# Turning attention weights through VectorE and DMA instead of TensorE in a two-mixer layer

### Which function is being tuned?

```python
h = rmsnorm(x, pre_g)
p = jnp.einsum('btd,de->bte', h, w_in)            # w_in 1024 x 3328
aq, ak, av, ag, bq, bk, bv, bg = split_projection(p)
# A: 8 heads (2 key heads) of 64, chunks of 64 queries see 128 keys, learned sinks, ALiBi
ya = sliding_window_sink_attention(aq, ak, av, sinks) * jax.nn.silu(ag)
#   s = q k / 8 - slope * dist;  p = softmax([s, sink])[..., :-1];  o = p v
# B: 4 heads, two softmax maps each, chunk-causal over blocks of 128 queries
yb = differential_attention(bq, bk, bv, lam, lambda_init, subln_g) * jax.nn.silu(bg)
#   attn = softmax(s0) - lam * softmax(s1);  o = rmsnorm(attn v) * (1 - lambda_init)
y = jnp.einsum('bte,ed->btd', jnp.concatenate([ya, yb], axis=-1), w_out)
return x + rmsnorm(y, post_g)
```

### What does the change do?

The A steps' weights are turned as B's are: VectorE turns 32x32 blocks of one step's 128x1024 weights, one DMA stores them to DRAM, and four read them back; all five are issued by SyncE's queue for A, while B's four reads stay with GpSimd. TensorE's 64 transposes and ScalarE's 16 copies of them go. The values' product comes three slots after the scores, with four buffers of weights instead of two. VectorE turns a step's weights first in the next slot, before that slot's bias instructions; the sums, their inverse and GpSimd's scaling are made once for two chunks, and within the step's own slot. The copy of A's result from PSUM moves from VectorE to ScalarE. The pieces are dealt anew within the slots of the heads: the A slots have 44 instead of 46, and the third head 39 instead of 37. B's finish comes one slot later, and two of the splits of w_out come later.

```diff
--- before.py
+++ after.py
@@ -85,17 +85,17 @@
 B_UNITS = B_HEADS * TILES
 
 
-PIECES_BESIDE = ([9, 6, 3, 3, 3, 3, 3, 6] + [6, 6, 4, 4, 4, 3, 3, 6] + [6, 6, 4, 4, 4, 4, 4, 5]
-                 + [7, 6, 6, 6, 6, 5, 5, 5]
+PIECES_BESIDE = ([8, 6, 3, 4, 3, 3, 3, 6] + [5, 5, 4, 4, 4, 4, 4, 6] + [5, 6, 4, 4, 4, 5, 5, 6]
+                 + [6, 6, 6, 6, 5, 5, 5, 5]
                  + [4, 6, 6, 6, 5, 6, 5, 5] + [8, 4, 3, 2])
 
-PIECES_AHEAD = {8: 1, 16: 1, 36: 1, 37: 1}
-MORE_AHEAD = {31}
+PIECES_AHEAD = {8: 2, 16: 1, 36: 1, 37: 1}
+VALUES_BEHIND = 3
 OUT_EVERY = 2
 AFTER_VALUES = 1
 MIX_AFTER = [1, 1, 2, 2, 3, 3, 3, 4]
 OUT_ORDER = [7, 6, 2, 0, 1, 3, 4, 5]
-ENDING = [None, "b_back", "b_root", "b_spread_out", "b_spread_in", "b_finish"]
+ENDING = [None, "b_back", "b_root", "b_spread_out", "b_spread_in", None, "b_finish"]
 
 
 def slope_a(h):
@@ -145,12 +145,8 @@
     order = [("b", u) for u in range(3 * TILES)] + [("a", p) for p in range(STEPS_A)]
     order += [("b", u) for u in range(3 * TILES, B_UNITS)]
     place = {unit: n for n, unit in enumerate(order)}
-    turns, due = {}, {}
-    for unit, n in place.items():
-        if unit[0] == "a":
-            turns[n + 1] = unit[1]
-        else:
-            due[n + 2] = unit[1]
+    due = {n + 2: unit[1] for unit, n in place.items() if unit[0] == "b"}
+    a_due = {n + VALUES_BEHIND: unit[1] for unit, n in place.items() if unit[0] == "a"}
 
     def values(u):
@@ -177,77 +173,64 @@
     for slot in range(len(order) + 4):
         kind, now = order[slot] if slot < len(order) else (None, None)
         count = PIECES_BESIDE[slot]
-        last = order[slot - 1] if 0 < slot <= len(order) else (None, None)
-        if last[0] == "a" and ("a_weights", 2 * last[1] + 1) not in steps:
-            steps.append(("a_weights", 2 * last[1] + 1))
         if kind != "a":
             vector_parts("gate")
         ahead = PIECES_AHEAD.get(slot, 0)
         take(ahead)
         count -= ahead
-        turning = turns.get(slot)
-        if turning is not None:
-            steps.append(("a_transpose", 2 * turning))
         if kind == "b" and now % TILES == TILES - 1:
             for later_n, half in held:
                 store(later_n, half)
             held.clear()
             vector_parts("store_low")
-        scored = (f"{kind}_scores", now) in steps
-        if kind and not scored:
+        turning = ("a", slot - 1 - 3 * TILES)
+        if turning in place:
+            steps += [("a_turn", turning[1]), ("a_return", turning[1])]
+        if slot in a_due:
+            steps.append(("a_values", a_due[slot]))
+        if kind:
             steps.append((f"{kind}_scores", now))
         if (kind, now) == ("b", B_UNITS - 1):
             steps += [("load_out", 0), ("load_out", 1)]
         elif (kind, now) == ("b", 3 * TILES + 2):
             steps.append(("load_out", 2))
-        vector_parts()
-        if turning is not None:
-            alone = 1 + scored
-            take(alone)
-            count -= alone
-            if kind == "a":
-                steps.append(("a_exp", 2 * now))
-            else:
-                steps.append(("b_exp", now))
-            steps.append(("a_transpose", 2 * turning + 1))
+        if kind == "a":
+            steps += [("a_bias", 2 * now), ("a_bias", 2 * now + 1), ("a_exp", 2 * now)]
+            vector_parts()
+            if slot in a_due:
+                steps.append(("a_out", a_due[slot]))
+            take(1)
             if slot in due:
                 values(due[slot])
-            beside = 2 + (slot in MORE_AHEAD)
-            take(beside)
-            count -= beside
-            if kind == "a":
-                steps += [("a_exp", 2 * now + 1), ("a_weights", 2 * now), ("a_scale", 2 * now)]
-            else:
-                steps += [("b_mix", now), ("b_turn", now), ("b_return", now)]
-            steps.append(("a_values", turning))
-            if kind == "a" and now + 1 < STEPS_A:
-                steps += [("a_weights", 2 * now + 1), ("a_scores", now + 1)]
-        else:
-            if kind == "b":
-                steps.append(("b_exp", now))
-                ahead = min(MIX_AFTER[now % TILES], count - AFTER_VALUES)
-                take(ahead)
-                count -= ahead
-                steps += [("b_mix", now), ("b_turn", now), ("b_return", now)]
-            if slot in due:
-                ahead = 1 if kind == "a" else max(0, count - AFTER_VALUES)
-                take(ahead)
-                count -= ahead
-                values(due[slot])
-            if kind == "a":
-                take(1)
-                count -= 1
-                steps += [("a_exp", 2 * now), ("a_exp", 2 * now + 1), ("a_weights", 2 * now), ("a_scale", 2 * now)]
-        if kind == "a":
-            steps.append(("a_scale", 2 * now + 1))
-        if kind == "a":
+            steps.append(("a_exp", 2 * now + 1))
+            take(2)
+            count -= 3
+            vector_parts()
             end_heads()
+            take(count // 2)
+            vector_parts()
+            steps += [("a_weights", now), ("a_scale", now)]
+            take(count - count // 2)
+            continue
+        vector_parts()
+        if kind == "b":
+            steps.append(("b_exp", now))
+            if slot in a_due:
+                steps.append(("a_out", a_due[slot]))
+            ahead = min(MIX_AFTER[now % TILES], count - AFTER_VALUES)
+            take(ahead)
+            count -= ahead
+            steps += [("b_mix", now), ("b_turn", now), ("b_return", now)]
+        if slot in due:
+            ahead = max(0, count - AFTER_VALUES)
+            take(ahead)
+            count -= ahead
+            values(due[slot])
         take(1)
         count -= 1
-        if kind != "a":
-            vector_parts("store_low")
-            end_heads()
-        if slot >= len(order) + 2:
+        vector_parts("store_low")
+        end_heads()
+        if slot == len(order) + 2:
             steps += [("split_out", outs.pop(0)), ("split_out", outs.pop(0))]
         take(max(0, count))
     last = (NU - 1) * 2 * PIECES
@@ -299,8 +282,8 @@
 
     weights_0 = [place(f"weights_0{n}", at, [P, SEQ]) for n, at in enumerate((140.25, 144.25, 152.25))]
     weights_1 = place("weights_1", 148.25, [P, SEQ])
-    a_weights = [place("a_weights0", 148.25, [P, 2, A_PAIRS, P]), place("a_weights1", 144.25, [P, 2, A_PAIRS, P])]
-    a_weightsT = place("a_weightsT", 152.25, [P, 2, A_PAIRS, P])
+    a_weights = [place(f"a_weights{n}", at, [P, SEQ]) for n, at in enumerate((148.25, 144.25, 152.25, 140.25))]
+    weights_24 = place("weights_24", 156.25, [P, SEQ])
 
     q_places = [164.25, 168.25, 172.25, 176.25, 156.25, 160.25]
     q_stack = [[place(f"q_stack{h}{m}", q_places[b], [P, SEQ], F32R) for m, b in enumerate(pair)]
...
@@ -488,9 +472,29 @@
 
         return 1024 * (c // 2 % 2) + 512 * (j // 2) + 2 * P * (c % 2) + P * (j % 2)
 
-    def a_weights_of(c):
-
-        return a_weights[c // 2 % 2][:, c % 2]
+    def a_block(p, c, j):
+
+
+        return a_weights[p % 4][:, :].rearrange("p (g b x) -> p b g x", g=4, x=GROUP)[:, A_PAIRS * (c % 2) + j]
+
+    def grouped(columns):
+
+        return columns.rearrange("p (g x) -> p g x", x=GROUP)
+
+    ORDER = [("b", u) for u in range(3 * TILES)] + [("a", p) for p in range(STEPS_A)]
+    ORDER += [("b", u) for u in range(3 * TILES, B_UNITS)]
+
+    def turn_number(kind, i):
+
+        return ORDER.index((kind, i))
...
@@ -646,6 +646,16 @@
             engine.dma_start(w_raw[:, n % RAW, :, to:to + count],
                              w_cols[:, :, first:first + count]).then_inc(w_loaded[n % RAW], 16)
             to += count
+
+    def turn_back(engine, n, tile, blocks, done):
+
+
+        width = GROUP * blocks
+        engine.wait_ge(turn_stored[n % 2], 16 * (n // 2 + 1))
+        for g in range(4):
+            engine.dma_start(by_group(tile[GROUP * g:GROUP * (g + 1)], blocks),
+                         turn_store[n % 2, g, :, 0:width].rearrange("(q k) x -> k q x", q=4)
+                         ).then_inc(done, 16)
 
     with nc.Block() as block:
 
...
                 elif step == "b_turn":
-                    turn(*i)
+                    u = i[0]
+                    turn(turn_number("b", u), weights_of(u), u % TILES + 1)
+                elif step == "a_turn":
+                    p = i[0]
+                    turn(turn_number("a", p), a_weights[p % 4], 2 * A_PAIRS)
+                elif step == "a_return":
+                    p = i[0]
+                    turn_back(sp, turn_number("a", p), a_weights[p % 4], 2 * A_PAIRS, returned("a", p))
                 elif step == "b_spread_out":
...
                 elif step == "a_scale":
-                    c = i[0]
-                    pool.wait_ge(a_inverted, c + 1)
-                    w = a_weights_of(c)
-                    r = inv_a[:, 4 * (c % 4):4 * (c % 4) + 4].unsqueeze(2).to_broadcast([P, A_PAIRS, P])
+                    p = i[0]
+                    pool.wait_ge(a_inverted, p + 1)
```

(148 more changed lines are left out.)

### What does the profiler show before the change?

One profiled execution on the slowest core, in us unless ns is written; L12 is line 12 of the kernel. 1 busy time (PEld: TensorE's weight loads), 2 busy tenths in 40 slices (PEclk: granted clock), 3 DMA queues, 4 the chain that ended last, 5 costly groups with the idle time before them and its releaser, 6 DMA issues.

```text
span 495.0 us, 7269 instructions
## 1 busy us (share of the span) xinstructions
PE 481.9 (97%) x2576; PEld 409.1 (83%) x2576; DVE 302.3 (61%) x682; ACT 228.8 (46%) x564; POOL 181.7 (37%) x259
## 2 busy tenths in 40 slices
PE   9999999999999989999999999999999999999995
PEld 9999988888788868887877777788888778888884
DVE  4968843677756857477745777666872593333432
ACT  7853734545525435344656757534350652223211
POOL 1071722375464651865254254346452100000000
PEclk9999999999999989999999999999999999999999
DMA  8920131245664467535421432252467216222222
GB/s 287 312 76 18 44 83 42 52 115 153 175 156 107 116 184 199 126 96 169 148 64 44 85 66 44 48 122 72 122 171 233 106 23 209 89 85 87 85 95 74
DMA packets 68307, 56.70 MB, mean 115 GB/s; under 512 B 29168, under 2 KB 58032, under 8 KB 68272
## 3 DMA queue, kind: packets, MB, share of 16 engines
q1 hardware_dynamic: 34704, 33.69, 22.9%
q10 hardware_dynamic: 28448, 13.11, 9.6%
q0 software_dynamic: 5120, 9.45, 7.3%
HBM read 38.94 MB, written 13.65 MB: 106 GB/s over the span
## 4 chain that ended last, share of the span: by engine, by line
PE 74%; DVE 8%; DMA 8%; issue 5%; ACT 3%; POOL 3%; SPq 0%; DVEq 0%; POOLq 0%; ACTq 0%
PE proj L1354 32%; PE scores L1458 15%; PE scores L1291 9%; PE banks L1391 4%; PE scores L1380 4%; DMA turn_store<-weights 3%; DMA weights<-turn_store 3%; ACT weights L953 3%; DVE weights L1165 2%; PE scores L1416 2%; POOL weights L810 2%; PE banks L1436 2%; DVE weights L1192 2%; PE banks L1424 1%; PE banks L1291 1%
## 5 line engine op out<-in xcount | busy, mean ns | idle before, releaser
L810 POOL DMA_DIRECT2D weights<-turn_store x128 | 70.0, 553 | 91.9 <-DMA turn_store<-weights 89.1
L775 POOL TENSOR_TENSOR w_lo<-w_raw,w_hi 128x256 fp32r<-128x256 f32 x84 | 70.3, 863 | 50.8 <-ACT w_hi L866 50.5
L1354 PE MATMUL proj<-hT_hi,w_lo 128*128 128x512 f32 x336 | 88.9, 399 | 0.0
L1354 PE MATMUL proj<-hT_lo,w_hi 128*128 128x512 f32 x336 | 88.0, 397 | 0.0
L1354 PE MATMUL proj<-hT_hi,w_hi 128*128 128x512 f32 x336 | 86.9, 396 | 0.7 <-DVE gate L1140 0.7
L953 ACT ACTIVATE weights<-weights,small 128x128 f32<-128x128 f32 (+7 forms) x64 | 49.2, 771 | 69.4 <-DVE small L1192 69.2
L1354 PEld LDWEIGHTS proj<-hT_hi,w_lo 128*128 128x128 f32 x336 | 62.1, 190 | 12.7 <-issue 0.4
L1354 PEld LDWEIGHTS proj<-hT_hi,w_hi 128*128 128x128 f32 x336 | 61.4, 188 | 13.3 <-DVE gate L1140 1.2
L1354 PEld LDWEIGHTS proj<-hT_lo,w_hi 128*128 128x128 f32 x336 | 61.3, 188 | 12.1 <-issue 0.4
L779 POOL TENSOR_TENSOR small<-small 128x4 f32<-128x4 f32 (+2 forms) x17 | 15.2, 892 | 109.3 <-DVE small L1270 91.1
L1192 DVE CUSTOM_DVE_ANT_1 weights<-scores,dist_b 128x128 f32<-128x128 f32 (+6 forms) x56 | 36.3, 684 | 17.3 <-PE scores L1380 17.1
(11 more groups left out here) (124 smaller groups left out, 741.4 us busy)
## 6 DMA issues: line engine op xcount, KB each, us to landing
w_raw<-in_w_in ACTq DMA_DIRECT2D x9, 512.0 KB, 3.9
w_raw<-in_w_in ACTq DMA_DIRECT2D x16, 256.0 KB, 3.8
x_res<-in_x SPq DMA_DIRECT2D x8, 512.0 KB, 4.5
out<-y_out ACTq DMA_DIRECT2D x14, 256.0 KB, 2.4
x_all<-in_xT SPq DMA_DIRECT2D x6, 512.0 KB, 7.2
k_stack<-k_stack SPq DMA_DIRECT2D x12, 256.0 KB, 3.7
w_raw<-in_w_in SPq DMA_DIRECT2D x4, 512.0 KB, 4.7
turn_store<-weights SPq DMA_DIRECT2D x4, 512.0 KB, 3.3
```

The lines of the kernel that those rows point to most:

```text
L775: nc.gpsimd.tensor_tensor(w_lo[:, n % SPLIT, k], w_raw[:, n % RAW, k], w_hi[:, n % SPLIT, k].bitcast(F32), ALU.subtract).then_inc(w_lo_rea ...
L810: pool.dma_start(by_group(weights_of(u)[GROUP * g:GROUP * (g + 1)], blocks), turn_store[u % 2, g, :, 0:width].rearrange("(q k) x -> k q x" ...
L1354: last = nc.tensor.matmul(to, w[:, slot, k, :], h[:, k, HALF * half:HALF * half + HALF], start=(p == 0 and k == first), stop=(p == PIECES ...
```

### What were the times without the change?

| what | value |
|---|---|
| median of the runs | 496.78 us |
| the profiled execution's own time | 496.85 us |
| its span | 495.0 us |
| TensorE busy (PE) | 481.9 us, 97% |
| VectorE busy (DVE) | 302.3 us, 61% |
| ScalarE busy (ACT) | 228.8 us, 46% |
| GpSimd busy (POOL) | 181.7 us, 37% |
| granted TensorE clock, mean | 0.996 of full speed |
| one A step, from scores to scores, with five pieces (297.51 to 305.41 us) | 7.90 us |
| the same with six pieces (288.75 to 297.51 us) | 8.8 us |
| B's largest store to DRAM (512 KB), median from issue to landing | 3.3 us |
| B's largest reads back (128 KB each, four of them) | 2.9 us |
| DMA share in 257 to 265 us, within the A steps | 0.03 |

### Faster or slower?

Slower: a run takes 1.4% more time than it did.

The changed kernel takes 504.79 us (median of 3 runs, 503.98 to 505.16) against 496.78 us before (496.65 to 500.96): the ratio is 1.0144, with a 95% interval of 1.0094 to 1.0193 (the two medians alone give 1.016). It is slower by about 1.4%. The forecast was 490.5 us, and faster by over 1%.

What follows compares the result with a forecast made beforehand. The prediction took TensorE's own time to bound the kernel where the change acts. From 496.8 us it took off 7.9 for transposes and a wait and added 1.6, giving 490.5 us, range 487.5 to 495.

Steps and rivals of the forecast that it cites:

- TensorE bounds the kernel, and removing its transposes frees 7.2 us: A steps: TensorE, busy 97% of the span, sets the time; dropping 16 groups of four transposes saves 0.44 to 0.46 us each.
- The loop takes 8 us or a little over: A steps: bias, eight exponentials, scaling and turn, ahead of the next bias, against 7 to 8 us of TensorE per slot.
- The slip: A steps: the other engines fall behind TensorE by about 0.7 us a step, first into slack from values three slots later.
- The store alone: A's weights to DRAM: B's largest store, 3.3 us, taken as part of some 6 us there and back.
- One to two us of new waits, late in the A steps: TensorE waits expected late in the A steps or at B's last head, 1 to 2 us.
- The sum: Whole kernel: 496.8 us before, less 7.9, plus 1.6, gives 490.5 us.
- The way to the other side: A steps: loop of 9 us or more, slack spent, TensorE waiting, 498 us; slower by over 1% had chance 0.07.

### Why was the prediction wrong?

The main cause, shown: in an A slot VectorE turned the last step's weights first, and this turn waits for GpSimd's scaling; only then came the bias of the next step, from which ScalarE's exponentials, the sums and the next scaling follow. That is a closed loop through three engines, and it came round every 10.05 us in the mean (eight turns from 252.68 to 323.05 us). TensorE had only 7.0 to 8.7 us of work from one step's scores to the next's (time less waits, with the sums put directly behind the exponentials, where the clock stayed full). TensorE waited 14.0 us ahead of A's values, 13.5 of them for ScalarE's copy of A's result out of PSUM, which stands behind the exponentials of the same loop. With VectorE's turn put behind the bias, and nothing else moved, the kernel took 491.63 us, 0.9869 of the kernel before, where the change had 1.0144.

- **TensorE bounds the kernel, and removing its transposes frees 7.2 us: right.** With VectorE's turn behind the bias, the same 2512 TensorE instructions as in the changed kernel were busy 473.5 us, against 481.9 with the transposes, at the same mean clock of 0.996. That is 8.4 us, a little more than the forecast, some of it perhaps from smaller things.
- **The loop takes 8 us or a little over: wrong, and the step that failed.** I had summed the bias, the exponentials, the scaling and the turn. That sum was good: the one time that nothing came between, from 306.45 to 314.26 us, it took 7.8 us. But the schedule put a query or key split, a gate, B's finish or a step of B's norm between the exponentials and the sums on VectorE, and low halves of weights and a root for B's norm ahead of the scaling on GpSimd. The other six of seven periods were 10.9, 10.2, 13.2, 9.9, 9.6 and 8.8 us. All this other work could be read in the same list of steps; I added up the loop's own instructions and not what the queues had in between. With the sums put directly behind the exponentials, and the turn still ahead of the bias, the period was 8.4 us in the mean and the kernel took 492.49 us. How a queue passes a delay on shows in the copy at 290.33 us: it takes 0.60 us and its input had been there since 279.7, but it stood behind exponentials that had waited 7.23 us. The Trainium skill, in "PSUM — Partial Sum Buffer", section "Engine vs sequencer instructions", says that the queues of ScalarE, VectorE and GpSimd are strictly first in, first out; by that rule, the trace agrees.
- **The slip is taken up by the three slots' distance, with a DMA round trip of some 6 us: wrong in path and in size.** The distance, from a step's scores to its values' product, helps only the weights. ScalarE's copy of A's result has none: it stands behind the next exponentials, so a late bias reached TensorE at once, and 13.5 of the 14.0 us were such waits. With this copy alone put ahead of the exponentials the kernel still took 504.94 us (1.0125 of the kernel before), and TensorE now waited 10.7 us for the weights from DRAM: at a period of 9.8 us the distance was spent too. The last step's trip is on the chain that ended last. Its pieces in the kernel after (start us, us):

```profile
323.05 1.26 DVE a_weights L1256
324.37 3.57 DMA turn_store<-a_weights
328.31 0.44 SPq L656
328.79 1.49 SPq L656
330.32 3.36 DMA a_weights<-turn_store
333.72 1.08 PE banks L1435 x8
```

  From the turn's end (324.31) to the product it is 9.4 us. I had added the store and a read, and left out that one queue issues four reads in turn: the last one's transfer began 2.4 us after the store had landed (327.94 to 330.32; one issue took 1.49 us here, where the median is 0.43). For loops of about 8 us the distance nearly covered the trip: with the turn moved behind the bias, where two trips took 9.2 and 10.2 us, 3.8 us of waits for these weights stayed.
- **The store alone: about right.** B's took 3.3 us in the median before; A's, by SyncE's queue, took 2.9 us in the median and 3.57 us in the last step. The Trainium skill, in "DMA: Bandwidth & Descriptors", section "Anatomy of one DMA — SWDGE (gpsimd) path", fits 2.0 us plus the bytes over 436 GB/s, for GpSimd's path; as an estimate that is 3.2 us for 512 KB. The trace comes near it, though by another path.
- **One to two us of new waits, late in the A steps: they were 14.0 us, the longest (3.41 and 4.70 us) in the middle of them, and the clock fell besides.** Behind the waits TensorE ran at a granted clock of 0.50, the 1.2 GHz level. The windows of the kernel after show it (start and end us, length, busy us and instructions of PE, PEld, DVE, ACT and POOL, then clock, DMA share and GB/s):

```profile
274.00:278.00 4.00, 0.59 (x4) 0.26 (x4) 3.92 (x18) 2.51 (x12) 0.00 (x0) 0.96 0.58 191
278.00:279.00 1.00, 1.00 (x6) 0.59 (x6) 0.00 (x0) 1.00 (x7) 0.00 (x0) 0.50 0.03 4
...
282.00:283.00 1.00, 1.00 (x6) 0.80 (x5) 1.00 (x2) 0.00 (x0) 0.00 (x0) 1.00 1.24 210
```

  The same instructions were busy 478.2 us here and 473.5 with the turn behind the bias, so the slow stretches cost 4.7 us. The trace of the kernel before shows it as well: behind a wait of 2.16 us that ended at 176.1 us the granted clock was 0.50 in each of the three microseconds from 177.
- **The sum.** Against the kernel before: 8.4 us less of work on TensorE, 4.7 us more for the slower clock, 10.8 us more of idle time (23.9 against 13.1: the 14.0 us of new waits, less some 3 us that other waits lost), together 7.1 us more, which is the difference of the spans (502.1 and 495.0). The forecast had 7.9 us less and 1.6 us more.
- **The way to the other side was named, and priced too low.** It said a loop of 9 us or more, with gates and splits in it, the three slots' distance spent by the middle, waits of over 1 us in the last steps and again for B's weights, and 498 us. The long loop is what came. Its other steps did not: the longest waits were in the middle and for the copy, and B's waits for its weights fell (3.9 to 2.4 us). Its time left out the clock. Even its 498 us are within 1% of the kernel before; slower by over 1%, as it came, had a chance of 0.07.

### What carries over to other kernels?

Where work is spread over engines that each take their list in order, look for a loop before counting busy time: an instruction that waits for the end of step n, placed ahead of the one that starts step n+1, makes the whole step serial. The period of such a loop is not the sum of its own instructions but of all that stands between them in each queue; put other work where the loop waits anyway, or start the next step first and finish the last one behind it (here 2.7% by moving VectorE's turn behind the bias). And don't trust the name of the last releaser: with ScalarE's copy moved ahead of its exponentials, the same loss came back as a wait for a DMA.

### What did the runs show of the hardware?

- TensorE's granted clock fell behind some waits and not behind others, and the length alone does not tell them apart. In the changed kernel a wait of 3.41 us was followed by 3 us at 0.50 (278 to 281 us), one of 4.70 us by 0.68, 0.50, 0.50 and 0.61 in the four microseconds from 291, and one of 2.57 us by 0.50 in each of the three from 312. Behind a wait of 0.97 us it stayed at 1.00 in each microsecond from 299 to 305. But behind a wait of 2.16 us it fell (the kernel before, at 176 us), and behind one of 2.36 us it stayed at 1.00 (313 to 318 us, with the sums put directly behind the exponentials). Behind the 3.41 us wait groups of instructions took 1.12 and 1.93 us that took 0.65 and 1.26 us behind the wait of 0.97 us.
- SyncE's queue took 1.73 to 1.95 us to issue four reads of 128 KB in seven of the eight steps, and 2.79 us in the last. The round trip of 512 KB through DRAM in turned order, from the turn's end to the product, was 9.4 us in the last step, and 9.2 and 10.2 us in two steps with the turn behind the bias: about three times the median of the store alone (2.9 us).
- A product on VectorE with two operands in SBUF was held up by GpSimd. With the sums directly behind the exponentials the gate's second instruction ran beside the scaling and took 1.75 us, where it takes 0.69 us without it; the first one, with an operand in PSUM, took its 0.69 us beside the same scaling. The second instruction began at 284.40 us; GpSimd's line beside it (start us, us):

```profile
283.68 1.92 POOL L837 TENSOR_TENSOR a_weights<-a_weights,small 128x1024 f32<-128x1024 f32 x1 [2.18 <-DVE small L1250]
```

  The scaling ended at 285.6 us and the product about half a microsecond later, as if it had only then begun. The same came again one step on (1.75 us from 292.63, beside a scaling from 291.92). And once it went the other way: B's finish on VectorE, with its large operands in SBUF, ran 1.10 us from 307.81, and the scaling that began at 307.97 took 2.73 us instead of 1.92. The Trainium skill, in "SBUF — State Buffer", section "SBUF: two separate sides", says that VectorE (with two inputs in SBUF) and a GpSimd instruction that reads SBUF share a pair of ports: whichever starts first has it for the whole instruction, and the other is blocked; by that rule, the trace agrees.
- How the pieces of the input projection are dealt among the slots moved the time nearly as much as the change did: with the counts of the first three heads and the A steps put back as before, the kernel took 510.62 us (1.0258 of the kernel before, where the change had 1.0144), and TensorE's waits for B's weights from DRAM were 8.4 us in the profiled execution, against 2.4. Of these, 5.1 us were ahead of one product, whose store took 4.25 us and whose last read took 5.32 us.
